# Zero matmuls, spreading matmuls and short-chunk products on all 128 rows of the array

### What does this kernel compute?

```python
def rms_norm(x, w):
    xf = x.astype(jnp.float32)
    y = xf * lax.rsqrt(jnp.mean(xf * xf, -1, keepdims=True) + RMS_EPS)
    return (y * w.astype(jnp.float32)).astype(x.dtype)

def mlstm(h, valid, w_in, gate_b, norm_w, w_out):      # 4 heads, q/k 128 wide, v 256 wide
    ...
    D = jnp.where(incl, b[..., :, None] - b[..., None, :] + lic[..., None, :], -jnp.inf)
    inter = b + m_st[..., None]
    m_t = jnp.maximum(jnp.max(D, -1), inter)
    wD = jnp.exp(D - m_t[..., None]) * jnp.einsum('bhnid,bhnjd->bhnij', qc, kc)
    ...
    num = sc[..., None] * jnp.einsum('bhnck,bhnkv->bhncv', qc, C_st) + jnp.einsum('bhnij,bhnjv->bhniv', wD, vc)
    ...

    for i in range(DEPTH):                             # DEPTH = 2
        a_in = rms_norm(hs, norm_w[i, 0])
        mix = gated_deltanet(a_in, ...) if i % 2 == 0 else mlstm(a_in, ...)
        hs = hs + keep * rms_norm(mix, norm_w[i, 1])
        f = conv_ffn(rms_norm(hs, norm_w[i, 2]), ...)
        hs = hs + keep * rms_norm(f, norm_w[i, 3])
```

### What was edited?

The zero matmul of `frame` contracts over 128 rows, with columns 128 onward of the mask `NM`, which are zero in every row, in place of one row. `tokens_out`, and the same step for the input norm, contract over all 128 rows also for the tiles of 2, 14 and 16 tokens; the identity's columns pick the rows that count. In the mLSTM mixer the score product of the 16-token key chunk writes 128 rows instead of 16, and the products with the values contract over 128 rows instead of 16 and write 128 rows instead of 2. For that, GpSimd clears `vt[:, 0]` and `WD[0]` at the start of the mixer, and VectorE waits for the clearing.

```diff
             def frame(out, first):
-                return mm(out, ones[0:1, :], NM[0:1, 0:out.shape[1]], first, not first)
+                return mm(out, ones, NM[:, 128:128 + out.shape[1]], first, not first)
...
             def tokens_out(b, x, n):
                 for q in range(GROUPS[n]):
                     o, W_ = tile_of(q, n)
-                    t = mm(psum[b][:, o:o + W_], tok(x)[0:W_, q:q + 1].broadcast_to([W_, 128]), ident[0:W_, 0:W_])
+                    t = mm(psum[b][:, o:o + W_], tok(x)[:, q:q + 1].broadcast_to([128, 128]), ident[:, 0:W_])
                 return t
...
                     for c, (o, P) in enumerate(TT):
                         n = T - KQ[c]
-                        t = mm(psum[bs[c > 0]][0:P, 256 * (c == 2):256 * (c == 2) + n], mkk[:, h, o:o + P], mq[:, h, KQ[c] - LATE:NQ])
+                        t = mm(psum[bs[c > 0]][:, 256 * (c == 2):256 * (c == 2) + n], mkk[:, h, o:o + 128], mq[:, h, KQ[c] - LATE:NQ])
...
                         for cj in range(ci + 1):
-                            Pj = TT[cj][1]
-                            t = mm(psum[b][0:Pi, 0:257], WD[cj][0:Pj, h, oi - KQ[cj]:oi - KQ[cj] + Pi], vt[0:Pj, cj, h, :], cj == 0, cj == ci)
+                            t = mm(psum[b][:, 0:257], WD[cj][:, h, oi - KQ[cj]:oi - KQ[cj] + 128], vt[:, cj, h, :], cj == 0, cj == ci)
...
                         for c, (o, P) in enumerate(TT):
-                            t = mm(psum[b][:, o:o + P], dum[0:P, 4 + c:5 + c].broadcast_to([P, 128]), ident[0:P, 0:P])
+                            t = mm(psum[b][:, o:o + P], dum[:, 4 + c:5 + c].broadcast_to([128, 128]), ident[:, 0:P])
...
                         w.wait_ge("me", h, c)
+                        w.wait_ge("vt1")
                         tt(WD[c][0:P, h, :], ps("mqk", h, int(c > 0))[0:P, 256 * (c == 2):256 * (c == 2) + n], ed[h % 2][c][0:P, :],
...
                 pool.memset(mtok[:, 0, :], 1.0)
+                pool.memset(vt[:, 0, :, 0:256], 0.0)
+                pool.memset(WD[0], 0.0)
                 pool.memset(vt[:, :, :, 256:257], 1.0).then_inc(*inc(("vt1",)))
```

### Where does the old version spend its time?

How to read it: one execution, slowest core, us unless ns; L and a number is a source line. 1 busy time by engine, 2 the same in 40 slices (tenths; PEclk the granted TensorE clock), 3 DMA queues, 4 the chain that set the end, 5 groups by cost and what they waited for, 6 DMA issues and landing times.

```text
span 1595.6 us, 34924 instructions
## 1 busy us (share of the span) xinstructions
PE 1560.5 (98%) x14121; PEld 1469.5 (92%) x14121; DVE 1120.0 (70%) x2295; ACT 883.1 (55%) x1957; POOL 369.8 (23%) x436
## 2 busy tenths in 40 slices
PE   7999999989999999999999999999999999999998
PEld 6987888979999999988899999989999998898998
DVE  4877676666688855756799976677766566676663
ACT  6765455645476653557486664544554554545454
POOL 5232123413233322001333441001302210040111
PEclk9999898989999998999799999999999999999999
DMA  6422031224475553433366766545445754543552
GB/s 211 120 82 81 28 95 54 82 80 143 133 208 173 175 182 120 149 116 111 117 190 183 202 217 199 178 140 171 126 140 173 228 191 148 156 140 115 159 177 88
DMA packets 65024, 230.60 MB, mean 145 GB/s; under 512 B 7312, under 2 KB 9488, under 8 KB 64864
## 3 DMA queue, kind: packets, MB, share of 16 engines
q1 hardware_dynamic: 60080, 218.20, 44.3%
q0 software_dynamic: 4208, 9.17, 1.9%
q10 hardware_dynamic: 576, 1.00, 0.2%
HBM read 223.11 MB, written 5.24 MB: 143 GB/s over the span
## 4 chain that ended last, share of the span: by engine, by line
PE 81%; DVE 7%; issue 5%; ACT 4%; POOL 2%; DMA 1%; SPq 0%; ACTq 0%; POOLq 0%; DVEq 0%
PE ps L703 78%; PE ps L707 3%; DVE arena L2413 2%; DVE splitL L2405 1%; ACT splitH L1815 1%; ACT arena L1820 1%; POOL sq L3220 1%; ACT L1820 1%; DVE mixT L2410 1%; DMA ring<-wst 1%; DVE arena L2410 0%; DVE arena L2421 0%; ACT sq L1820 0%; DVE mixT L2413 0%; DMA arena<-x 0%
## 5 line engine op out<-in xcount | busy, mean ns | idle before, releaser
L2405 DVE TENSOR_TENSOR splitL<-ring,splitH 128x512 fp32r<-128x512 f32 x767 | 570.9, 771 | 188.6 <-ACT splitH L1815 179.1
L703 PE MATMUL ps<-aH,splitH 128*128 128x256 f32 (+2 forms) x2232 | 661.2, 297 | 4.3 <-ACT aH L1820 2.9
L703 PE MATMUL ps<-aH,splitL 128*128 128x256 f32 (+2 forms) x2232 | 638.9, 287 | 0.0
L703 PE MATMUL ps<-aL,splitH 128*128 128x256 f32 (+2 forms) x2232 | 624.8, 286 | 0.0
L1815 ACT ACTIVATE splitH<-ring 128x512 fp32r<-128x512 f32 x824 | 481.0, 623 | 120.0 <-PE ps L703 104.7
L703 PEld LDWEIGHTS ps<-aH,splitH 128*128 128x128 f32 x2232 | 427.6, 192 | 17.6 <-issue 6.7
L703 PEld LDWEIGHTS ps<-aH,splitL 128*128 128x128 f32 x2232 | 428.3, 192 | 0.1
L703 PEld LDWEIGHTS ps<-aL,splitH 128*128 128x128 f32 x2232 | 419.6, 190 | 0.6
L703 PE MATMUL ps<-arenaR,splitH 128*128 128x256 f32 (+2 forms) x1856 | 351.9, 289 | 1.5 <-ACT arena L1820 1.1
L703 PEld LDWEIGHTS ps<-arenaR,splitH 128*128 128x128 f32 x1856 | 290.9, 191 | 4.2 <-ACT arena L1820 1.6
L703 PE MATMUL ps<-arenaR,splitL 128*128 128x256 f32 (+2 forms) x928 | 264.9, 285 | 0.0
(11 more groups left out here) (206 smaller groups left out, 1340.6 us busy)
## 6 DMA issues: line engine op xcount, KB each, us to landing
ring<-wst SPq DMA_DIRECT2D x412, 512.0 KB, 3.9
mem_scratch<-arenaR POOLq DMA_DIRECT2D x16, 128.0 KB, 3.7
arenaR<-mem_scratch POOLq DMA_DIRECT2D x4, 512.0 KB, 8.8
rel_scratch<-arena POOLq DMA_DIRECT2D x8, 255.5 KB, 4.5
arena<-x SPq DMA_DIRECT2D x2, 512.0 KB, 5.0
arena<-mem POOLq DMA_DIRECT2D x2, 512.0 KB, 4.3
arena<-rel_scratch POOLq DMA_DIRECT2D x1, 1024.0 KB, 9.0
cst_sb<-cst SPq DMA_DIRECT2D x1, 515.0 KB, 7.6
```

What stands on the lines that cost most here:

```text
L703: return pe.matmul(out, lhsT, rhs, start=start, stop=stop)
L2405: dve.tensor_tensor(lo, raw, hi.bitcast(F32), ALU.subtract).then_inc(*inc(("lo_dve", q)))
```

### How long did it take before?

| what | value |
| --- | --- |
| timed runs | 1597.98, 1594.77, 1593.54 us (median 1594.77) |
| profiled execution, span | 1595.6 us |
| TensorE matmul busy | 1560.5 us (98%) |
| TensorE weight load busy | 1469.5 us (92%) |
| VectorE, ScalarE, GpSimd busy | 1120.0, 883.1, 369.8 us |
| chain that ended last | TensorE 81%, VectorE 7%, issue 5%, ScalarE 4% |
| mean granted TensorE clock | 0.969 of full speed |

### What happened to the run time?

The edit saved 0.54% of the run time.

The changed kernel took 1587.48 us (median of 7 runs, 1579.62 to 1589.10), the kernel before, beside it, 1596.04 us (median of 7, 1593.29 to 1602.00): ratio 0.9946, 95% interval [0.9923, 0.9969], about 8.6 us faster. The profiled execution's span fell from 1595.6 to 1585.7 us.

The account below looks back on a forecast made before the run. TensorE was taken to bound the kernel almost everywhere; about +0.5 us for the matmuls, against perhaps 0 to 3 us of clock at each of three block ends, made -1 us likeliest: 1593.5 us, range 1587 to 1599 us.

Parts of the forecast that it names:

- no change: Whole kernel: time within 0.3% of the kernel before, chance 0.57; faster by over 0.3% 0.25, slower by over 0.3% 0.18.
- the one gain that the prediction priced: At three ends of blocks: TensorE's half clock returns a little earlier through fuller matmuls, perhaps 0 to 3 us each.
- rows alone cost next to nothing: All changed matmuls: more rows barely lengthen a record; zero matmul on one row 269 ns, tally over 128 rows 273 ns.
- +0.5 us for the matmuls themselves: Direct sum: 44 zero matmul records under 0.2 us, eight mixer records writing 128 rows instead of 2 0.3 us.
- The filled products have nothing to win: In the mixer, where filled products are long: TensorE's clock already stands at 1.00, so nothing to win.
- The way in which it might have ended slower: Planning model admits side work earlier; TensorE waits, one more half-clock stretch of some 12 us costs about 6 us: 1601 us.

### Why was the prediction right in its range and wrong in its reason?

The kernel came out 8.6 us faster than the kernel before (1587.48 us against 1596.04), inside the predicted 1587 to 1599 us and 6 us below the predicted 1593.5; no change had been held the likeliest, and that was wrong. That the time lies in the range, half a microsecond above its lower end, is in part luck: the one gain that the prediction priced was up to 3 us of clock at each of three ends of blocks, and about half of the measured gain came from the mLSTM mixer, where it saw nothing to win.

- **The step that failed: "rows alone cost next to nothing", +0.5 us for the matmuls themselves.** In its place the runs show a gain of 4.5 us in the mixer, 4.0 of it in stretches at full clock, and of 0.9 us at two ends of blocks at full clock. The prediction set mean durations of groups side by side (16 rows 427 ns, 128 rows 415 ns; one row 269 ns, 128 rows 273 ns). Matmul records overlap, and what a change of shape costs stands between the starts: the two records of the zero matmul ahead of a spreading are 0.38 us long on one row and on 128 rows, yet from their start to the spreading's it is 0.31 us and 0.24 us. The Trainium skill, Perfetto Trace Analysis, section Tensor Engine Instruction, says that the end of a TensorE record is an estimate from the instruction's size and an SBUF delay. These rows agree: the lengths are equal, the starts are not.
- **What was there instead, and the main cause: passages between a part of the array and the whole.** A passage is a step from a matmul on few rows or columns to one on all 128, or back. In the mixer, the four stretches of products with the short chunk, which also hold the next head's scores, fell from 18.32 to 14.31 us at full clock, and the mixer's stage from 130.45 to 125.92 us; with that part of the change alone it was 125.95 us, without it 130.39 us. Between 16 and 128 rows a passage had cost about 0.2 us: the weight load came only after a gap of 0.33 to 0.44 us. With 64 rows in place of 128 the gaps came back (4.54 us a stretch; the stage 129.04 us), with 112 rows they did not (3.86 us; 3.85 with 128). The mixer's stage took 125.9 to 126.0 us in all five traced executions with its products on the whole array (112 rows among them), and 130.4 to 130.5 us in both with the old ones. Against the 8.6 us this is 4.5.
- **The Trainium skill says the same of the mechanism.** TensorEngine Tiling (Array Packing), section Key Properties: "Changing tiling mode (not just tile) drains the TensorE". Its section Available Configurations lists tiles of 32, 64 and 128 rows. By that rule 112 rows need the whole array and 64 do not, as measured; the 0.2 us is measured here.
- **The ends of blocks: the gain was foreseen, its source only in part.** There, zero matmuls open and close the sums over features, and short runs of matmuls spread one factor per token over the partitions. The prediction allowed 0 to 3 us at each of three ends, by the clock alone. The five ends fell from 67.49 us to 59.88 with the change, and took 60.8 to 61.5 us in the three other executions with zero matmuls and spreading both on all rows; an execution with the old ends and the new mixer had 65.76. So the gain there is 4.2 to 7.6 us. With the zero matmuls alone on all rows the ends took 61.15 us, with the spreading alone 64.13. Where the clock is 1.00 throughout, fuller zero matmuls shorten an end from 12.65 to 12.10 us and from 7.34 to 6.97 us, and at full clock the eight spreading records take 1.04 us for 1.25: passages again.
- **The rest at the ends is clock, and that the change caused it is not shown.** At the end of the first feed-forward block the clock stood at half for 6.8 us in four executions with zero matmuls and spreading both full, for 10.2 us in three with one of them or neither, and for 17.1 us in the traced execution before (these stretches reach some microseconds into the next block). At the mLSTM mixer's end it was 17.1 us before, and among the four with both full 10.2, 13.7, 17.1 and 17.1 us. Whether the fuller rows, the shorter time ahead of them or chance keeps the clock up isn't settled.
- **The filled products have nothing to win, since their clock is already 1.00: wrong for the same reason.** The clock was 1.00 before and after, and the largest single gain that the runs pin down was there.
- **The way in which it might have ended slower,** an earlier admission of side work with one more half-clock stretch, didn't come. The planner moved some matmuls of the relative biases within the first feed-forward block, and the time from the first of these matmuls to the zero matmul at that block's end is 202.5 us before and 202.1 after.

What stays open: how the 8.6 us divide to the microsecond. Between the two traced executions the mixer and the ends gained 4.5 + 7.6 = 12.1 us, more than the timed 8.6, and the stage ahead of the first end, which the change hardly touches, took 2.7 us longer. That stage took 399 to 410 us in the eight traced executions, with the clock at half for 37.5 us of it in the shortest and 61.4 us in the longest, so single times differ by more than a part of the change is worth. The mixer's part alone measured 0.48%, the ends' part alone 0.46%, the whole 0.54%, with intervals of 0.2% to either side.

### What carries over to other kernels?

Matmuls on few rows or few columns that stand among full ones are not cheap for being small: where unused rows can be zero, or unused outputs be left unread, give them the shape of their neighbours. Judge it by the starts and by the gaps ahead of weight loads, not by the mean length of records. The filling need not reach 128 rows: 112 did as well, 64 did not.

### What was unexpected of the hardware?

- A passage between few rows and 128 cost about 0.2 us with 16 rows as with 64; 112 rows among 128 cost 0.01 us in 3.85.
- Writing 128 rows of results where 2 are read, and contracting over 128 rows where 16 count, made a stretch 22% shorter (4.93 to 3.85 us).
- In eight traced executions of kernels that hardly differ there, the stage ahead of the first end of a block varied by 11 us (399.4 to 410.4 us), with the granted clock's half-speed stretches at other places. The kernel before, by itself, took 1585.86 to 1604.29 us in 23 runs.
